# Six small transfers of a one-core decoder-layer kernel move from SyncE's queue to GpSimd's

**Trace summary.** One profiled execution on the slowest core, in us unless ns is written; L12 is line 12 of the kernel. 1 busy time (PEld: TensorE's weight loads), 2 busy tenths in 40 slices (PEclk: granted clock), 3 DMA queues, 4 the chain that ended last, 5 costly groups with the idle time before them and its releaser, 6 DMA issues.

```text
span 1216.5 us, 17289 instructions
## 1 busy us (share of the span) xinstructions
PE 1183.0 (97%) x7276; PEld 507.0 (42%) x7276; DVE 382.6 (31%) x541; ACT 237.2 (20%) x561; POOL 67.9 (6%) x70
## 2 busy tenths in 40 slices
PE   8999999999999999999999999999999999999996
PEld 4555545545343443434343434434343434343432
DVE  5999984434112122111111111211111111111113
ACT  3121263423011112112110102111111111110112
POOL 3222112320000000000000000000000000000000
PEclk9999999999999999999999999999999999999998
DMA  9999999999999999999999999999999999999996
GB/s 351 411 378 400 373 360 385 397 400 348 414 430 427 428 428 427 429 429 429 427 429 429 426 431 427 428 429 428 429 427 429 428 427 429 427 428 429 427 423 256
DMA packets 50570, 500.64 MB, mean 412 GB/s; under 512 B 5736, under 2 KB 6400, under 8 KB 19424
## 3 DMA queue, kind: packets, MB, share of 16 engines
q1 hardware_dynamic: 42720, 430.22, 84.6%
q0 software_dynamic: 7520, 69.47, 14.1%
q10 hardware_dynamic: 288, 0.34, 0.1%
HBM read 495.29 MB, written 4.72 MB: 411 GB/s over the span
## 4 chain that ended last, share of the span: by engine, by line
PE 67%; DMA 22%; DVE 5%; issue 3%; ACT 1%; SPq 0%; DVEq 0%
PE psum L1066 24%; DMA arena<-w_gate_up 18%; PE psum L1097 14%; PE psum L959 6%; PE psum L556 3%; DVE arena L1668 3%; DMA arena<-w_down 3%; PE psum L979 3%; PE psum L965 2%; PE psum L648 2%; PE psum L991 2%; PE psum L777 2%; PE psum L998 1%; DMA arena<-w_in 1%; PE psum L475 1%
## 5 line engine op out<-in xcount | busy, mean ns | idle before, releaser
L1066 PE MATMUL psum<-arena 128*64 128x512 f32 x1920 | 421.5, 594 | 11.7 <-DMA arena<-w_gate_up 11.7
L1066 PEld LDWEIGHTS psum<-arena 128*64 128x64 f32 x1920 | 135.0, 137 | 294.6 <-issue 267.8
L2016 DVE TENSOR_SCALAR arena<-psum 128x512 f32<-128x512 f32 x32 | 22.1, 692 | 674.6 <-PE psum L1066 635.6
L1097 PE MATMUL psum<-arena 128*64 128x512 f32 x960 | 212.6, 595 | 0.0
L1246 ACT ACTIVATE arena<-psum 64x512 f32<-64x512 f32 (+6 forms) x193 | 97.6, 509 | 388.1 <-PE psum L1097 170.7
L1668 DVE STREAM_TRANSPOSE arena<-arena 128x2048 f32<-128x2048 f32 x32 | 121.3, 3946 | 0.4 <-DMA arena<-cache_k,arena 0.3
L1097 PEld LDWEIGHTS psum<-arena 128*64 128x64 f32 x960 | 66.2, 136 | 124.3 <-issue 122.5
L556 PE MATMUL psum<-arena 128*128 128x512 f32 x224 | 103.2, 604 | 1.6 <-DMA arena<-w_in 0.9
L1521 ACT ACTIVATE arena<-arena 128x512 f32<-128x512 f32 x30 | 18.9, 631 | 412.3 <-DVE arena L2016 412.3
L959 PE MATMUL psum<-arena 128*128 128x128 f32 x512 | 76.8, 293 | 0.2 <-DVE arena L1928 0.2
L959 PEld LDWEIGHTS psum<-arena 128*128 128x128 f32 x512 | 66.4, 199 | 16.7 <-issue 12.7
(11 more groups left out here) (261 smaller groups left out, 696.5 us busy)
## 6 DMA issues: line engine op xcount, KB each, us to landing
arena<-w_gate_up SPq DMA_DIRECT2D x128, 2048.0 KB, 30.7
arena<-w_down SPq DMA_DIRECT2D x60, 2048.0 KB, 31.6
arena<-w_in SPq DMA_DIRECT2D x6, 2048.0 KB
arena<-w_down SPq DMA_DIRECT2D x7, 1024.0 KB, 35.7
arena<-w_out SPq DMA_DIRECT2D x2, 2048.0 KB
arena<-w_in SPq DMA_DIRECT2D x2, 1024.0 KB, 9.1
out<-arena POOLq DMA_DIRECT2D x1, 2048.0 KB, 19.6
out<-arena SPq DMA_DIRECT2D x3, 512.0 KB, 3.1
```

What stands on the lines that cost most here:

```text
L1066: last = mm(psum[64 * g:64 * (g + 1), b, :], xt[:, 2 * kk + m, lhs], gate_slot[slot][:, m, c:c + 512], start=False, stop=kk == 3 and m == ...
L1097: last = mm(psum[64 * g:64 * (g + 1), 2, :], at_sb[:, m, SLOTS * q:SLOTS * (q + 1)], down_slot[slot][:, m, 512 * g:512 * (g + 1)], start=q ...
```

**Starting point.**

| What | Value |
|---|---|
| Median of three runs | 1219.9 us (1218.15 to 1221.4) |
| Profiled execution, its own time | 1218.39 us |
| Its span in the profile | 1216.5 us |
| Mean granted clock of TensorE | 0.997 |
| TensorE matmuls busy | 1183.0 us, 97% of the span |
| VectorE, ScalarE, GpSimd busy | 382.6, 237.2 and 67.9 us |
| Bytes moved | 500.64 MB, mean 412 GB/s |
| Transfers of SyncE's and GpSimd's queues (q1, q0) | 84.6% and 14.1% of the 16 DMA engines' span |

**Reference program.**

```
z      = rmsnorm(x) @ w_in                      # 3584 columns, split over two groups of heads
ret    = chunked retention with a recurrent state (4 heads of 128); the new states are outputs
moba   = block-sparse attention over a paged cache of keys and values (8 heads of 64)
h      = x + concat(ret, moba) @ w_out
logits = rmsnorm(h) @ router_w + router_b       # top 4 of 32 experts, softmax of the four
for each expert e:
    u   = tok @ w_gate_up[e] + b_gate_up[e]     # 1024 x 2048
    a   = min(glu, 7) * sigmoid(1.702 * glu) * (clip(lin, -7, 7) + 1)
    acc = acc + gate[:, e] * (a @ w_down[e] + b_down[e])   # 1024 x 1024
y      = rmsnorm(h + acc) * final_norm_g
```

**Patch.** The six transfers are issued by GpSimd. The sample's x goes right behind the memset that it needs; the two of the late constants follow behind a wait for `o_norm1`, ahead of the multiplication of the router's weights; the three biases follow behind the memsets of the routing. SyncE loses the six issues and the waits for `o_norm1`, `y_zero` and `moe_zero`, and gets a wait for `sum1` ahead of turn 3.

```diff
@@ -2221,6 +2221,12 @@
             pool.wait_ge(*mark["sum1"])
             link(g_.memset(y[:, 2, :], 0.0))
             pool.sem_inc(y_zero, 1)
+            pool.dma_start(y[0:NS, 2, :], x_s).then_inc(y_s_in, 16)
+            pool.wait_ge(*mark["o_norm1"])
+            a = table["iota"][0]
+            pool.dma_start(at(LT, 448), t["shape_consts"][:, a:a + 448]).then_inc(late_in, 16)
+            a, n = table["ones"]
+            pool.dma_start(ones, t["shape_consts"][:, a:a + n]).then_inc(late_in, 16)
             pool.wait_ge(router_in, 32)
             g_.tensor_tensor(rw, rw, gain[:, 8:16].unsqueeze(2).broadcast_to([P, KC, E]), ALU.mult)\
                 .then_inc(rw_ready, 1)
@@ -2228,6 +2234,10 @@
             link(g_.memset(lg.rearrange("p a b -> p (a b)"), 0.0))
             link(g_.memset(out2, 0.0))
             pool.sem_inc(moe_zero, 1)
+            for b in range(2):
+                pool.dma_start(bgu[E * b:E * (b + 1)],
+                               t["b_gate_up"][0].rearrange("e (g b c) -> b e g c", g=2, b=2)[b]).then_inc(bias_in, 16)
+            pool.dma_start(out2[0:E, :], t["b_down"][0]).then_inc(bias_in, 16)
             pool.wait_ge(*mark["w_out"])
             g_.memset(sgt, 0.0)
             g_.memset(rankm.rearrange("p a b -> p (a b)"), BIG)
@@ -2301,25 +2311,14 @@
             load_turn(1)
             sp.wait_ge(v_used, V_SETS)
             load_turn(2)
-            sp.wait_ge(*mark["o_norm1"])
-            a = table["iota"][0]
-            sp.dma_start(at(LT, 448), t["shape_consts"][:, a:a + 448]).then_inc(late_in, 16)
-            a, n = table["ones"]
-            sp.dma_start(ones, t["shape_consts"][:, a:a + n]).then_inc(late_in, 16)
-            sp.wait_ge(y_zero, 1)
-            sp.dma_start(y[0:NS, 2, :], x_s).then_inc(y_s_in, 16)
+            sp.wait_ge(*mark["sum1"])
             sp.wait_ge(st2_ready, 1)
             sp.wait_ge(ret_ready, 1)
             sp.wait_ge(*mark["vblk3"])
             load_turn(3)
             load_turn(4)
             sp.wait_ge(state_stored, 16)
-            for b in range(2):
-                sp.dma_start(bgu[E * b:E * (b + 1)],
-                             t["b_gate_up"][0].rearrange("e (g b c) -> b e g c", g=2, b=2)[b]).then_inc(bias_in, 16)
             load_turn(5)
-            sp.wait_ge(moe_zero, 1)
-            sp.dma_start(out2[0:E, :], t["b_down"][0]).then_inc(bias_in, 16)
             sp.wait_ge(wo_full, 3)
             load_turn(6)
             sp.wait_ge(*mark["w_out"])
```

**Predicted.** The weight stream, running without holes once TensorE frees slot 0, was taken to bound the kernel. SyncE 0, GpSimd 0, x's wait 6.8 and the clock 1.5 made 8.3 us later: 1228.2 us, range 1221.0 to 1233.5 us.

**After the run.** The kernel now needs 0.87% more time.

The changed kernel takes **1230.2 us** in the median of six runs (1228.08 to 1231.86), the kernel before 1219.93 us beside it (six runs, 1218.15 to 1221.4). The ratio is 1.0087, 95% interval 1.0076 to 1.0097: 10.3 us slower. The profiled execution of the changed kernel took 1230.81 us, with a span of 1228.9 us and a mean granted clock of 0.993.

What follows compares the result with a forecast made beforehand.

Steps and rivals of the forecast that it cites:

- What bounds the kernel: Whole kernel: weights at 428 GB/s set the end; each microsecond TensorE reaches slot 0 later moves it by one.
- SyncE, 0: SyncE's queue: turns 3 and 4 go out at least 1.5 us earlier, but the full ring makes that worth nothing.
- GpSimd's own time, 0: GpSimd ahead of the router's multiplication: three issues, at most 1.73 us each, move it 5.2 us, hidden; no cost.
- The landing of x behind the store: GpSimd's queue: x lands after the 2048 KB store of the states, at 277.0 us (272.7 to 279.0).
- I take 276.5 us: GpSimd's queue: the chosen landing time of the 2048 KB store, between bounds of 272.2 and 278.5 us.
- the upper bound: GpSimd's queue: the store is served last of three, after turns 3 and 4, and lands at 278.5 us.
- TensorE's delay: TensorE's transposes of the sample's rows, at 271.57 us before: start 6.8 us late (2.5 to 8.8).
- The clock: TensorE after its idle time: clock falls to 1.2 GHz, 3.0 us at half speed, 1.5 us lost.
- The sum: At slot 0, the holes and the end: 0 + 0 + 6.8 + 1.5 = 8.3 us later.
- x not held up: Rival at GpSimd's queue: x lands at 265.2 us, no wait appears, 1219.9 us, no change; chance 0.14.
- The long hold: Rival: turns 5 and 6 delay x and the constants, the ranks wait another 3 us; 1233 to 1237 us; chance 0.10.
- The gain: Rival: the holes in the DMA rate close, SyncE's 1.5 to 3.5 us count; 1216.4 to 1218.4 us; chance 0.02.

Runs made afterwards that it cites:

- filled kernel: The kernel before with 8 filling products, each followed by 28 empty instructions, put in front of TensorE's wait for the sample's rows: 1235.0 us, ratio 1.0116.
- the kernel with the store behind: The changed kernel with GpSimd issuing the 2048 KB store of the states behind x and the constants: 1220.4 us, ratio 1.000.
- half store: The changed kernel storing only the first four of the eight sampled states (1024 KB): 1227.9 us, ratio 1.0076.

**Why the prediction held, and where its terms were off.**

**What bounds the kernel**: the stream of weights from slot 0 on. It held for delays ahead of slot 0 (one for one over ten profiles, 428 GB/s from 320 us on). It isn't the only bound: TensorE was busy in all of 320 to 810 us, and 15 us that it lost inside the loop of a filled kernel moved the end by 7 us.

**SyncE, 0**: held. Three kernels that free SyncE of issues and delay nobody (only the biases, six on ScalarE, store on SyncE) stand at ratios of 0.9994 to 0.9997, with 1 in each interval.

**GpSimd's own time, 0**: held, with the issues shorter than the bound of 1.73 us.

**The landing of x behind the store**: the mechanism held, the size was too small. Forecast 277.0 us, measured 279.7, or 278.2 with the 1.5 us taken off that came from ahead. The step that was mis-sized is "I take 276.5 us" for the store: 277.5 us on the same terms. I had put the three transfers' bytes in one sum with a mean rate, which ends at 275.4 us, and leant on it; the order of the upper bound, the store served last of three, is what happened, 1.0 us before that bound's time. The Trainium skill (DMA: Bandwidth & Descriptors, Queues, rings and completion order) has each engine take turns packet by packet, and the prediction had set the upper bound, 278.5 us, beside that. The landings (turn 3 at 270.8, turn 4 at 277.1, store at 279.0 us) agree with it. TensorE's delay was 8.0 us (281.08 less 271.57, less 1.5), forecast 6.8.

**The clock**: the fall to the lower level held, its price was 2.6 us where I had put 1.5. I had counted 3.0 us at half speed from the kernel's start. In the windows the clock was low from 276.4 us (0.55 on average in 276 to 280) to 286.6 us (0.67 in 284 to 288), and 5.5 us of that were work. The fall came 3.3 us after TensorE's last matmul (269.54 plus 3.60), where the kernel's end had shown about two microseconds.

**The sum**: forecast 8.3 us, measured 10.3 us in the medians and 10.6 us at slot 0 (308.86 less 296.78, less 1.5), which is 8.0 for the wait and 2.6 for the clock. Both terms were too small, by 15% and by 40%, and so they added up.

**The rivals**: x not held up was refuted by the landing and by the kernel with the store behind. The long hold didn't come about in the changed kernel: the last of the constants landed at 281.3 us, and VectorE came to its wait for them at 284.1 us and first needed them at 289.2. A wait for the constants did show in the kernel with x back on SyncE, but there they landed at 281.6 us, no later than here; VectorE was only there earlier. The mechanism itself, turn 5 in the way of the small transfers, is perhaps in the 3.8 us of the half store. The gain was refuted by three kernels.

**What to carry to other kernels.**

Before a small transfer is moved to another queue, ask what stands on that queue at that time and what runs beside it: 128 KB that somebody waits for cost 8 to 10 us behind a 2 MB store, and nothing in front of it. The store itself took 23.9 us beside two weights and 13.5 us without them, so bound the landing behind such a store by "last of all". And a wait of several microseconds on TensorE is to be priced with what the clock takes afterwards, here 2.6 us on 8.0, and 4.1 us on 2.1 in the profile with x back on SyncE.

**What the runs showed that I had not expected.**

- The kernels with instructions added ahead of the expert loop lost 7 us from slot 0 on, with 69 instruction packets in place of 32, about 2.1 us of idle time at each of four turns, and, in the filled kernel before, the clock at its lower level behind three of these. Empty instructions that bring the number to 256 didn't help. Whoever adds filling work to such a kernel has to measure that first.
- In the kernel with x back on SyncE TensorE had been idle for only 2.23 us when the clock was then found at the lower level over 288 to 296 us, and its runs spread over 9 us, where those of the other kernels spread over 1 to 6 us.
- Half of the store's bytes took four fifths of its time (19.1 of 23.9 us) while two weights were in line.
